# A two-layer retention and convolution trunk: turned keys in the rotating PSUM banks, and value and query/key tiles in turn

## The chip, the cores and the metric

The kernel runs on all 8 cores of one Trainium2 chip. Each core takes two of the 16 sequences, and no core needs anything from another. The metric is the device time of the slowest core, in microseconds (us). Engines are named as in the profile: PE is TensorE's matmuls, PEld its weight loads, DVE VectorE, ACT ScalarE, POOL GpSimd, and SP SyncE, which here only issues DMAs.

## The reference

Two layers, each of the form x <- x + RMSNorm_post(W_out(concat(branch, memory attention) * silu(gate))). Layer 0's branch is a retention with per-head decay in chunks of 128 tokens, layer 1's a gated causal convolution of width 31 with a layer norm. The parts that matter:

```python
D_MODEL, BATCH, SEQ, MEM_LEN = 1024, 16, 2048, 256     # BRANCH_WIDTH 1536, 8 heads of 128 (keys) and 192 (values)
def step(state, qkv):                                  # one chunk of the retention
    scores = jnp.einsum('bihd,bjhd->bhij', qn, kn) * intra[None]
    inner = jnp.einsum('bhij,bjhv->bihv', scores, vn)
    cross = jnp.einsum('bihd,bhdv->bihv', qn, state) * xi[None, :, :, None]
    new_state = state * chunk_decay + jnp.einsum('bjhd,bjhv->bhdv', kn * zeta, vn)
    return new_state, inner + cross
def conv_branch(proj, dw_w, dw_b, ln_g, ln_b):
    glu = u * jax.nn.sigmoid(g)
    y = depthwise_causal_conv(glu, dw_w) + dw_b
    return jax.nn.silu(layernorm(y, ln_g, ln_b)), xq, gate
# in each layer
    h = rmsnorm(x, norm_pre_g[i])
    branch, xq, gate = retention_branch(h @ ret_w_in[j], positions)     # layer 0
    branch, xq, gate = conv_branch(h @ conv_w_in[j], ...)               # layer 1
    xa = memory_attention(xq, mem_k, mem_v)                             # 4 heads, 256 memory rows
    y = jnp.concatenate([branch, xa], axis=-1) * jax.nn.silu(gate)
    x = x + rmsnorm(y @ w_out, norm_post_g[i])
```

## The kernel before

**Tiling.** A core's 4096 tokens are eight groups of T = 512 tokens, four chunks of 128 each. A section is one layer of one group; (0,k) is the retention section of group k and (1,k) its convolution section. `walk` lays them out in the order (0,0), (0,1), (1,0), (0,2), (1,1), and so on to (0,7), (1,6), (1,7). Every engine's program comes from the same walk: `section0`, `section1`, `head_tiles` and `out_proj` call the steps of an engine's class in one fixed order, written out by hand. An engine works through its instructions in that order, and waits on semaphores where another engine must come first.

**A section** starts with tiles of its own input projection (`head_tiles`: 16 in layer 0, 8 in layer 1) while the blocks of the section before get their last treatment (`ln_block`, the layer norm of a convolution block; `ret_out` and `ret_norm`, the last retention step). `out_proj` then makes the output projection of the section before, in four halves (`out_half`), each pair followed by `out_scale`. After it come 16 retention steps s, or 12 convolution blocks cb, and in them the residual of the section before (`residual`), more projection tiles, the scores of the memory attention (`mem_scores`, `mem_exp`) and the norm of the next section's rows: `norm_load` (SyncE loads 128 rows), `norm_square` (ScalarE sums their squares), `norm_row` (GpSimd's power and ScalarE's scaling) and `norm_turn` (TensorE turns them).

**Tiles of the projection.** `value` tiles (8 matmuls of 384 columns) are copied out of PSUM by ScalarE, with a scale (L1366, tile V). `qk` tiles (8 of 512) are rotated by VectorE in two products (L1136, L1139, tile G), which GpSimd then adds (L1548, tile QK). Gates and memory queries (`feature`) are evicted by ScalarE (L1389, yT; L1387, xqT). Of a convolution block `up` and `gate_in` are gated by ScalarE and VectorE (L1398, L1150). Each head pair has one weight for its four value tiles and one for its four query/key tiles.

**PSUM.** It has eight banks. Banks 0 to 2 rotate: `tile_bank` gives the next of them to each projection tile, to each turn of probabilities and to each score of the memory attention. `fill` makes TensorE wait until the bank's last content was read. Bank 3 takes turned tiles, the retention's turned queries and keys (`ret_keys`) and turned outputs; bank 4 takes retention scores, 5 and 7 outputs, 6 the state's update; the output projection uses 4 to 7.

**A retention step.** `ret_keys` turns four 128x128 tiles of QK (L838, ident,QK), ScalarE copies them to qkT (L1490), `ret_scores` multiplies them (L993), VectorE masks the scores, `ret_out` multiplies with values and state (L1008, L1011, L1016), `ret_norm` normalises (ScalarE L1456, after GpSimd's power L1594), `ret_turn` turns the result. The turn of a memory head's probabilities P (L838, ident,P) is copied by ScalarE (L1482, PT).

**Weights.** They come in f32. In (0,0), (0,1) and (1,0) most are loaded in four quarters each into stages in convT by SyncE, cast to bf16 into a slot of WS by ScalarE (L725) or GpSimd (L727), and stored to HBM in bf16. Those in `s_cast` are cast on the way by a DMA that GpSimd issues (`cast`). From then on `w_issue` loads bf16 weights into the three slots WS0 to WS2 (NWS = 3): the load of weight i + 3 is issued when the last tile of weight i is done. SyncE issues all these loads and stores in program order, with `w_issue` at L1635, X at L1688, stage to glu_s at L1778 and the convolution's copies at L1792 and L1795.

**The output norm.** ScalarE squares each output half (L1305), VectorE multiplies it with its gain (L1274, in `out_scale`); in `residual` VectorE adds the two halves' sums (L1281), scales them (L1285), GpSimd takes the power (L1525) and VectorE adds the row (L1291).

## Time and profile before

| | before |
|---|---|
| median of 3 runs (lowest, highest) | 2797.1 us (2796.61, 2809.66) |
| the profiled execution | 2821.36 us |
| its span, on core 5, the slowest | 2819.5 us |
| spans of the eight cores | 2769.4 to 2819.5 us |
| median span, cores 0 to 3 and 4 to 7 | 2785.1, 2794.3 us |
| granted TensorE clock, cores 0 to 3 and 4 to 7 | 0.952, 0.951 of full speed |
| TensorE, VectorE, ScalarE, GpSimd busy | 84%, 43%, 46%, 17% of the span |

The profile shows one execution on its slowest core. Times in it count from the span's start. A line such as L832 is a line of the program, often that of a helper: L832 holds the matmuls of every projection tile, L838 every turn. The releaser behind "<-" is the instruction that ended a wait. Sections can be told apart on TensorE by the first matmul after the statistics of the layer norm or the last retention step; (1,0) lies between 440.3 and 669.0 us, (0,5) between 1624.9 and 1781.7, and (1,4) between 1781.7 and 1945.0.

### The profile page before, as it was taken

The numbers are of one execution on the slowest core, as the hardware profiler recorded it, in microseconds if no ns is written. First come the engines' busy times: TensorE is split into PE (matmuls) and PEld (weight loads), VectorE is DVE, ScalarE is ACT, GpSimd is POOL, SyncE is SP. The second block draws the span as 40 slices with busy tenths as digits, with TensorE's granted clock in tenths as the row PEclk, the third lists the DMA queues.
The fourth block names the chain that finished last, engine by engine and source line by source line (L and its number), as shares of the span: only waits on it lengthen the run. The fifth ranks groups of instructions, "written<-read, shape, count | busy, mean of one in ns | idle before, by whom it ended". The sixth has DMA issues, their size and how long they took to land.

```text
span 2819.5 us, 49448 instructions; the slowest of 8 cores (2769.4 to 2819.5 us)
## 1 busy us (share of the span) xinstructions
PE 2369.3 (84%) x14864; PEld 1136.1 (40%) x14864; DVE 1222.9 (43%) x2970; ACT 1294.0 (46%) x2665; POOL 469.7 (17%) x846
## 2 busy tenths in 40 slices
PE   2778777668988998989988898989988998988885
PEld 1344343223443445434443345434453444433332
DVE  3254252305553267335553257235563257333424
ACT  3465362424463447344463447344463446444342
POOL 2343131111220014001220014001130013100000
PEclk9899899889999999999999999999999999999898
DMA  7985868985448644665447644664537744665653
GB/s 229 264 271 165 228 158 247 241 199 169 152 139 237 199 152 162 203 188 189 143 137 239 195 146 164 193 194 165 180 122 236 212 136 150 206 197 166 214 169 107
DMA packets 205518, 526.11 MB, mean 187 GB/s; under 512 B 24272, under 2 KB 121680, under 8 KB 179408
## 3 DMA queue, kind: packets, MB, share of 16 engines
q1 hardware_dynamic: 195936, 514.73, 58.5%
q0 software_dynamic: 7600, 7.41, 1.9%
q8 instruction: 130, 2.13, 0.3%
q14 instruction: 124, 1.02, 0.1%
q10 hardware_dynamic: 1728, 0.83, 0.1%
HBM read 453.55 MB, written 84.08 MB: 191 GB/s over the span
## 4 chain that ended last, share of the span: by engine, by line
PE 41%; DMA 21%; issue 9%; DVE 9%; ACT 8%; SPq 8%; POOL 3%; ACTq 1%; DVEq 0%; POOLq 0%
PE psum L832 23%; PE psum L1042 12%; DMA glu_s<-stage 12%; SPq L1792 4%; PE psum L838 2%; DMA X<-x 2%; PE psum L935 2%; DMA convT<-conv_w_in 2%; DMA convT<-ret_w_in 1%; DVE G L1139 1%; DVE convT L1173 1%; DMA convT<-ret_w_out 1%; DVE convT L1180 1%; ACT qkT L1490 1%; ACT ON L1456 1%
## 5 line engine op out<-in xcount | busy, mean ns | idle before, releaser
L832 PE MATMUL psum<-hT,WS 128*128 128x512 bf16 x4128 | 1013.2, 396 | 113.1 <-ACT yT L1389 44.0
L832 PEld LDWEIGHTS psum<-hT,WS 128*128 128x128 bf16 x4128 | 398.2, 101 | 633.9 <-issue 243.1
L1042 PE MATMUL psum<-WS,yT 128*128 128x512 bf16 x2048 | 455.3, 383 | 22.7 <-DVE yT L1187 15.8
L832 PE MATMUL psum<-WS,hT 128*128 128x384 bf16 (+1 forms) x2080 | 438.9, 364 | 38.2 <-ACT V L1366 22.8
L1525 POOL TENSOR_TENSOR small<-small,mhalf 128x1 f32<-128x1 f32 x132 | 77.4, 586 | 1412.6 <-DVE small L1285 939.6
L1042 PEld LDWEIGHTS psum<-WS,yT 128*128 128x128 bf16 x2048 | 201.0, 99 | 270.9 <-issue 37.9
L832 PEld LDWEIGHTS psum<-WS,hT 128*128 128x128 bf16 x2080 | 200.9, 100 | 227.7 <-issue 67.8
L1274 DVE TENSOR_TENSOR convT<-psum,gpost 128x512 f32<-128x512 f32 x128 | 88.5, 691 | 442.6 <-ACT junk L1305 441.8
L1548 POOL TENSOR_TENSOR QK<-G 128x512 bf16<-128x512 f32 x128 | 170.5, 1337 | 444.3 <-DVE G L1139 443.3
L1389 ACT ACTIVATE yT<-psum 128x512 bf16<-128x512 f32 x256 | 151.1, 597 | 159.7 <-PE psum L832 159.4
L1150 DVE SCALAR_TENSOR_TENSOR stage<-z,psum 128x512 bf16<-128x512 f32 x96 | 66.0, 687 | 352.7 <-ACT z L1398 352.7
L1305 ACT ACTIVATE junk<-psum 128x512 bf16<-128x512 f32 x128 | 76.4, 597 | 286.2 <-PE psum L1042 285.4
L935 PE MATMUL psum<-G,CW 128*32 128x512 bf16 x3072 | 195.9, 400 | 8.0 <-DMA CW<-cw_s 8.0
L1398 ACT ACTIVATE z<-psum 128x512 f32<-128x512 f32 x96 | 57.2, 596 | 261.5 <-PE psum L832 261.5
L1470 ACT ACTIVATE P<-psum,small 128x256 bf16<-128x256 f32 x256 | 119.8, 480 | 41.4 <-DVE small L1200 41.2
L1305 ACT ACTIVATE hb<-X 128x1024 bf16<-128x1024 f32 x68 | 72.3, 1063 | 142.0 <-DMA X<-x 109.4
L1366 ACT ACTIVATE V<-psum,zs 128x192 bf16<-128x192 f32 x256 | 93.1, 417 | 90.8 <-PE psum L832 90.7
L1456 ACT ACTIVATE ON<-psum,small 128x192 bf16<-128x192 f32 x256 | 116.7, 509 | 34.4 <-POOL small L1594 34.4
L1136 DVE TENSOR_TENSOR G<-psum,cosb 128x512 f32<-128x512 f32 x128 | 88.0, 687 | 98.4 <-PE psum L832 98.3
L1441 ACT ACTIVATE ab<-convT,lnb,lng 128x512 bf16<-128x512 f32 x96 | 78.0, 812 | 102.4 <-DVE convT L1180 99.8
L725 ACT ACTIVATE WS<-convT 128x1024 bf16<-128x1024 f32 (+1 forms) x56 | 55.5, 997 | 141.6 <-DMA convT<-conv_w_in 66.5
L1195 DVE TENSOR_REDUCE small<-psum 128x2 f32<-128x512 f32 x128 | 87.8, 686 | 75.3 <-PE psum L962 75.3
(97 smaller groups left out, 2751.5 us busy)
## 6 DMA issues: line engine op xcount, KB each, us to landing
WS<-wo_s SPq DMA_DIRECT2D x60, 1024.0 KB, 6.3
WS<-wfm_s SPq DMA_DIRECT2D x52, 1024.0 KB, 7.5
G<-glu_s SPq DMA_DIRECT2D x384, 135.0 KB, 3.8
WS<-wug_s SPq DMA_DIRECT2D x42, 1024.0 KB, 6.1
X<-x SPq DMA_DIRECT2D x64, 512.0 KB, 7.5
X<-xm_s SPq DMA_DIRECT2D x64, 512.0 KB, 6.6
WS<-wqk_s SPq DMA_DIRECT2D x28, 1024.0 KB, 6.0
CW<-cw_s SPq DMA_DIRECT2D x96, 256.0 KB, 4.7
```

The source lines that it names most:

```text
L832: ins = t.matmul(out, lhsT=l, rhs=r, start=(i == 0), stop=(i == len(pairs) - 1))
L935: ins = t.matmul(psum[32 * q:32 * q + 32, b, :], lhsT=CWb[cb % 3][:, q, i, :], rhs=G[:, cb % 3, q, 4 * i:4 * i + T], start=(i == 0), stop= ...
L1042: ins = t.matmul(bank(b), lhsT=yT[:, OUT_ROWS[8 * h + i], h_cols(c)], rhs=w_tile(w)[:, i, :], start=(h == 0 and i == 0), stop=(h == 1 and ...
L1136: v.tensor_tensor(out=t14, in0=p4, in1=cosb[:, c, :].unsqueeze(1).unsqueeze(1).broadcast_to([128, 4, 2, 64]), op=ALU.mult)
L1274: v.tensor_tensor(out=otmp[c][:, 512 * nb:512 * nb + 512], in0=bank(4 + c), in1=gpost[:, L, 512 * nb:512 * nb + 512], op=ALU.mult).then_in ...
L1305: a.activation(out=out, in_=in_, func=AF.Square, accum_out=accum).then_inc(s_sq, 1)
L1366: ins = a.activation(out=V[hp % 2][:, c, h * DV:(h + 1) * DV], in_=bank(b)[:, h * DV:(h + 1) * DV], func=AF.Copy, scale=zs[:, 2 * hp + h:2 ...
L1389: a.activation(out=yT[:, j - 4, :], in_=bank(b), func=AF.Silu).then_inc(s_free[b], 1)
L1456: ins = a.activation(out=ON[r % 2][:, h * DV:(h + 1) * DV], in_=bank(5 + r % 2 * 2)[:, h * DV:(h + 1) * DV], func=AF.Identity, scale=r_rs[ ...
L1470: ins = a.activation(out=P[c % 2][:, h, :], in_=bank(b)[:, q * MEM:q * MEM + MEM], func=AF.Exp, scale=SCALE, bias=p_nm[c % 2][:, h:h + 1], ...
L1548: p.tensor_tensor(out=QK[hp % 2][:, c, :], in0=t1b[c % 2], in1=t2b[c % 2], op=ALU.add).then_inc(s_qk, 1)
L1792: q.dma_start(out=G[32 * o:32 * o + 32, cb % 3, :, 0:540], in_=glu_s[s, cb].rearrange("(q c) t -> c q t", c=32)[:, :, t0 + o + 1:t0 + o + 541]
```

## The change

1. The first sixteen tiles of (0,k), from k = 2 on, alternate between `value` and `qk`. In k = 0 and 1 each head pair still has four value tiles, then four query/key tiles.
2. Rows for the next section are loaded one step (layer 0) or block (layer 1) earlier. In layer 1 their squares come ahead of the gate's eviction, and their scaling after the third tile of the block.
3. Five more weights are cast by GpSimd's DMAs: ug2 to ug5, which hold the two halves of the convolution's gated input (two DMAs each), and the second feature weight of layer 1, fm1. Six weights are cast in (0,1) (ug2, ug3, ug4, fm1, ug5, fm2), two in (1,0) by `gate_in` (fm3, fm4), and the four output weights as before in `ln_sum`.
4. The turned queries and keys of a retention step take the next of the three rotating banks, not bank 3.
5. The square of the layer norm's mean is made by ScalarE from bank 5, not by VectorE.
6. The sum and scaling of the output norm move from `residual` into `out_scale`, after each chunk's second half, and GpSimd's power with them.

The diff:

```diff
@@ -229,3 +229,5 @@
         hp, i = i // 8, i % 8
-        if i < 4:
+        if k > 1:
+            (e.qk if i % 2 else e.value)(k, hp, i // 2)
+        elif i < 4:
             e.value(k, hp, i)
@@ -253,4 +255,4 @@
             e.mem_scores(0, k, s - 4)
-        if after is not None and 9 <= s < 13:
-            e.norm_load(after[0], after[1], s - 9)
+        if after is not None and 8 <= s < 12:
+            e.norm_load(after[0], after[1], s - 8)
         if before is not None and s < 4:
@@ -361,4 +363,6 @@
             e.ln_sum(k, cb - 2)
-        if after is not None and 5 <= cb < 9:
-            e.norm_load(after[0], after[1], cb - 5)
+        if after is not None and 4 <= cb < 8:
+            e.norm_load(after[0], after[1], cb - 4)
+        if after is not None and 6 <= cb < 10:
+            e.norm_square(after[0], after[1], cb - 6)
         if cb < 8:
@@ -374,7 +378,6 @@
             e.mem_turn(1, k, cb - 1)
-        if after is not None and 6 <= cb < 10:
-            e.norm_square(after[0], after[1], cb - 6)
-            e.norm_row(after[0], after[1], cb - 6)
         if cb >= 4:
             gate(1)
+        if after is not None and 6 <= cb < 10:
+            e.norm_row(after[0], after[1], cb - 6)
         if after is not None and after[0] == 0 and cb in (8, 9):
@@ -664,3 +667,3 @@
                 continue
-            if src[:2] == ("out", 1) or src[:2] == ("fm", 1) and src[2] > 1:
+            if src[:2] == ("out", 1) or src[:2] == ("fm", 1) and src[2] > 0 or src[0] == "ug" and src[1] > 1:
                 s_cast[src] = sem("cast_" + "_".join(str(x) for x in src))
@@ -984,4 +987,5 @@
                         t.wait_ge(s_qk, N.at("qk", (k, hp, c)))
-                        fill(("rk", r), 3)
-                        turned(3, QK[hp % 2][:, c, :], 4).then_inc(s_full[3], 1)
+                        b = tile_bank()
+                        fill(("rk", r), b)
+                        turned(b, QK[hp % 2][:, c, :], 4).then_inc(s_full[b], 1)
 
@@ -1163,5 +1167,2 @@
                         v.wait_ge(*empty(("lm", k)))
-                        v.tensor_tensor(out=VAR[:], in0=MEAN[:], in1=MEAN[:], op=ALU.mult).then_inc(s_ln, 1)
-                        N.up("ln", (k, 0))
-                        v.wait_ge(s_ln, N.at("ln", (k, 0)))
                         v.wait_ge(*full(("lq", k)))
@@ -1276,2 +1277,10 @@
                                             ).then_inc(s_free[4 + c], 1)
+                            if nb == 1:
+                                v.tensor_tensor(out=o_rs[c], in0=o_ss[c][:, 0:1], in1=o_ss[c][:, 1:2], op=ALU.add
+                                                ).then_inc(s_on, 1)
+                                N.up("on", (L, k, c))
+                                v.wait_ge(s_on, N.at("on", (L, k, c)))
+                                v.tensor_scalar(out=o_rs[c], in0=o_rs[c], scalar1=1.0 / D, scalar2=EPS,
+                                                op0=ALU.mult, op1=ALU.add).then_inc(s_ms, 1)
+                                N.up("ms", ("op", L, k, c))
 
@@ -1279,10 +1288,2 @@
                         i = xnum["r", L, k, c]
-                        v.wait_ge(s_sq, N.at("sq", ("op", L, k, 1, c)))
-                        v.tensor_tensor(out=o_rs[c], in0=o_ss[c][:, 0:1], in1=o_ss[c][:, 1:2], op=ALU.add
-                                        ).then_inc(s_on, 1)
-                        N.up("on", (L, k, c))
-                        v.wait_ge(s_on, N.at("on", (L, k, c)))
-                        v.tensor_scalar(out=o_rs[c], in0=o_rs[c], scalar1=1.0 / D, scalar2=EPS,
-                                        op0=ALU.mult, op1=ALU.add).then_inc(s_ms, 1)
-                        N.up("ms", ("op", L, k, c))
                         v.wait_ge(s_xl[i % 3], 16 * (i // 3 + 1))
@@ -1421,3 +1422,4 @@
                         a.wait_ge(*full(("lm", k)))
-                        a.activation(out=MEAN[:], in_=bank(5), func=AF.Copy, scale=1.0 / BW).then_inc(s_free[5], 1)
+                        a.activation(out=MEAN[:], in_=bank(5), func=AF.Copy, scale=1.0 / BW)
+                        a.activation(out=VAR[:], in_=bank(5), func=AF.Square, scale=1.0 / BW).then_inc(s_free[5], 1)
 
@@ -1489,4 +1491,5 @@
                             a.wait_ge(*full(("o", r - 2)))
-                        a.activation(out=qkT[r % 2][:], in_=bank16(3)[:, 0:512].rearrange("p (x t) -> p x t", x=4),
-                                     func=AF.Copy).then_inc(s_free[3], 1)
+                        b = N.full(("rk", r))[0]
+                        a.activation(out=qkT[r % 2][:], in_=bank16(b)[:, 0:512].rearrange("p (x t) -> p x t", x=4),
+                                     func=AF.Copy).then_inc(s_free[b], 1)
 
@@ -1515,2 +1518,6 @@
                         p.dma_start(out=w_dst(w), in_=rows(w_in_d[1], 2 * BW + 512 * w[2], 512)).then_inc(s, 16)
+                    elif w[0] == "ug":
+                        p.dma_start(out=wug_s[w[1]][:, :, 0:256], in_=rows(w_in_d[1], 256 * w[1], 256)).then_inc(s, 16)
+                        p.dma_start(out=wug_s[w[1]][:, :, 256:512], in_=rows(w_in_d[1], BW + 256 * w[1], 256)
+                                    ).then_inc(s, 16)
                     else:
@@ -1570,2 +1577,4 @@
                         cast_quarters(p, 1, ("ug", k, cb // 2), cb % 2 * 2 + 1, 4)
+                        if k == 0 and cb in (1, 3):
+                            cast()
 
@@ -1595,3 +1604,3 @@
                         N.up("rs", r)
-                        if r in (17, 22, 27):
+                        if r in (17, 20, 22, 25, 27, 30):
                             cast()
@@ -1601,4 +1610,6 @@
                             cast()
-                    def residual(self, L, k, c):
-                        power(o_rs[c], 1, ("op", L, k, c))
+                    def out_scale(self, L, k, nb):
+                        if nb == 1:
+                            for c in range(NCH):
+                                power(o_rs[c], 1, ("op", L, k, c))
 
@@ -1630,3 +1641,3 @@
                     if src in s_cast:
-                        q.wait_ge(s_cast[src], 32 if src[0] == "out" and src[3] == 0 else 16)
+                        q.wait_ge(s_cast[src], 32 if src[0] == "ug" or src[0] == "out" and src[3] == 0 else 16)
                     else:
```

TensorE, step 6 of the retention loop of (0,2), with what each first matmul waits for. `bank_free1` is that bank 1 has been read out. The order before:

```order
L832 MATMUL psum<-WS,hT 128x384 [waits bank_free2]
L832 MATMUL psum<-WS,hT 128x384 x7
L838 MATMUL psum<-ident,P 128x128 [waits softmax_prob,bank_free0]
L838 MATMUL psum<-ident,P 128x128 x7
L838 MATMUL psum<-ident,QK 128x128 [waits rotated_tile,bank_free3]
L838 MATMUL psum<-ident,QK 128x128 x3
L962 MATMUL psum<-memkT,xqT 128x256 [waits bank_free1]
L962 MATMUL psum<-memkT,xqT 128x256
L832 MATMUL psum<-WS,hT 128x512 [waits bank_free2]
L832 MATMUL psum<-WS,hT 128x512 x7
```


The same place after the change:

```order
L997 MATMUL psum<-qkT 128x128 [waits bank_free0,bank_free4]
L997 MATMUL psum<-qkT 128x128
L835 MATMUL psum<-WS,hT 128x384 [waits bank_free0]
L835 MATMUL psum<-WS,hT 128x384 x7
L841 MATMUL psum<-ident,P 128x128 [waits softmax_prob,bank_free1]
L841 MATMUL psum<-ident,P 128x128 x7
L841 MATMUL psum<-ident,QK 128x128 [waits rotated_tile,bank_free2]
L841 MATMUL psum<-ident,QK 128x128 x3
L965 MATMUL psum<-memkT,xqT 128x256 [waits bank_free0]
L965 MATMUL psum<-memkT,xqT 128x256
L835 MATMUL psum<-WS,hT 128x512 [waits bank_free1]
L835 MATMUL psum<-WS,hT 128x512 x7
```


One more tile now draws from banks 0 to 2: the turned queries and keys wait for bank 2, no longer for bank 3, and the query/key tile of 128x512, which had bank 2 where the turn of probabilities had bank 0, now has bank 1, as that turn does.

TensorE, the first tiles of (0,2), with the numbers of the weight slots (WS0 to WS2). The order before:

```order
L832 MATMUL psum<-WS1,hT1 128x384 [waits bank_free7,bank_free1]
L832 MATMUL psum<-WS1,hT1 128x384 x7
L832 MATMUL psum<-WS2,hT1 128x512 [waits ws_in2,bank_free2]
...
L832 MATMUL psum<-WS0,hT1 128x384 [waits bank_free0]
L832 MATMUL psum<-WS0,hT1 128x384 x7
L832 MATMUL psum<-WS1,hT1 128x512 [waits ws_in1,bank_free1]
```

And after:

```order
L835 MATMUL psum<-WS1,hT1 128x384 [waits bank_free7,bank_free0]
L835 MATMUL psum<-WS1,hT1 128x384 x7
L835 MATMUL psum<-WS2,hT1 128x512 [waits bank_free1]
L835 MATMUL psum<-WS2,hT1 128x512 x7
L835 MATMUL psum<-WS0,hT1 128x384 [waits ws_in0,bank_free2]
L835 MATMUL psum<-WS0,hT1 128x384 x7
L835 MATMUL psum<-WS1,hT1 128x512 [waits ws_in1,bank_free0]
```

Before, four query/key tiles (WS2) and four value tiles (WS0) stand between the last tile of the weight in slot WS1 and the first that needs the next weight in that slot. After, one query/key tile and one value tile do.

ScalarE in (1,0), blocks 6 and 7. hb,small is `norm_square`, hb<-X,small `norm_row`, z the first half of a gate of the convolution, yT a gate of the mixer. The order before:

```order
L1398 ACTIVATE z<-psum 128x512 [waits bank_full1,bank_free2]
L1305 ACTIVATE hb,small<-X 128x1024 [waits bank_full0,x_in0,square_sum]
L1333 ACTIVATE hb<-X,small 128x1024 [waits rstd]
L1389 ACTIVATE yT<-psum 128x512 [waits bank_full2]
L1410 ACTIVATE convT<-psum,dwb 128x512 [waits bank_full4]
L1417 ACTIVATE ysq<-psum,dwb 128x512 [waits ln_sum_done]
L1398 ACTIVATE z<-psum 128x512 [waits bank_full1,bank_free0]
L1305 ACTIVATE hb,small<-X 128x1024 [waits bank_full0,x_in1,square_sum]
```

And after:

```order
L1306 ACTIVATE hb,small<-X 128x1024 [waits bank_full1,x_in0,square_sum]
L1399 ACTIVATE z<-psum 128x512 [waits bank_full0,bank_free1]
L1390 ACTIVATE yT<-psum 128x512 [waits bank_full1]
L1334 ACTIVATE hb<-X,small 128x1024 [waits rstd]
L1411 ACTIVATE convT<-psum,dwb 128x512 [waits bank_full4]
L1418 ACTIVATE ysq<-psum,dwb 128x512 [waits ln_sum_done]
L1306 ACTIVATE hb,small<-X 128x1024 [waits bank_full2,x_in1,square_sum]
L1399 ACTIVATE z<-psum 128x512 [waits bank_full0,bank_free2]
L1390 ACTIVATE yT<-psum 128x512 [waits bank_full1]
L1334 ACTIVATE hb<-X,small 128x1024 [waits rstd]
```

The square of a row comes ahead of z and not behind it, and the row's scaling behind yT; the load that it waits for (x_in0, x_in1) is issued one block earlier.

## Rows read from the trace of the kernel before

**Rows 1.** The page, busy time of each engine, with its share and instructions

```profile
PE 2369.3 (84%) x14864; PEld 1136.1 (40%) x14864; DVE 1222.9 (43%) x2970; ACT 1294.0 (46%) x2665; POOL 469.7 (17%) x846
```

**Rows 2.** Windows: stretch, us, busy PE PEld DVE ACT POOL, clock, DMA share, GB/s

```profile
250.50:440.30 189.80, 150.65 (x873) 78.36 (x872) 80.26 (x229) 89.42 (x194) 59.01 (x103) 0.91 0.70 183
440.30:669.00 228.70, 162.11 (x989) 69.08 (x990) 47.68 (x112) 74.56 (x140) 23.23 (x30) 0.86 0.82 225
1624.90:1781.70 156.80, 140.32 (x862) 73.75 (x861) 102.41 (x259) 90.79 (x196) 44.20 (x84) 0.99 0.44 149
...
sum 974.60, PE 880.95 PEld 390.99 DVE 285.58 ACT 378.46 POOL 34.96; mean PE 146.83 PEld 65.17 DVE 47.60 ACT 63.08 POOL 5.83
```

**Rows 3.** TensorE's waits in (1,0): us, times, longest; then a timeline row

```profile
PE psum L832 <- POOL WS L727: 17.3, 2, 10.4
PE psum L832 <- ACT yT L1389: 14.9, 3, 6.2
PE psum L832 <- DVE stage L1150: 13.5, 2, 7.1
...
477.77 8.63 PE L832 MATMUL psum<-hT,WS 128*128 128x512 bf16 x32 [6.88 <-POOL WS L727]
```

**Rows 4.** ScalarE's waits in (1,0)

```profile
ACT WS L725 <- DMA convT<-conv_w_in: 62.5, 8, 16.4
```

**Rows 5.** Timelines of ScalarE and SyncE, and TensorE's waits, in (1,4)

```profile
1896.96 1.06 ACT L1305 ACTIVATE hb<-X 128x1024 bf16<-128x1024 f32 x1 [5.30 <-DMA X<-x]
...
1889.40 0.38 SPq L1688 DMA_DIRECT2D X<-x  x1
...
1902.13 0.38 SPq L1688 DMA_DIRECT2D X<-x  x1
...
PE psum L832 <- ACT yT L1389: 6.3, 3, 3.1
```

**Rows 6.** Timelines at the head of (1,4); VectorE's waits in (0,5)

```profile
1834.46 1.28 DVE L1291 SCALAR_TENSOR_TENSOR X<-convT,small,X 128x1024 f32<-128x1024 f32 x1 [0.81 <-POOL small L1525]
...
1839.64 0.59 PE L962 MATMUL psum<-memkT,xqT 128*128 128x256 bf16 x2 [4.05 <-ACT P L1470]
...
DVE X L1291 <- POOL small L1525: 4.0, 4, 1.2
```

**Rows 7.** Timelines of TensorE and ScalarE in the retention loop of (0,5)

```profile
1735.42 1.89 PE L832 MATMUL psum<-WS,hT 128*128 128x512 bf16 x8
...
1740.83 1.89 PE L832 MATMUL psum<-WS,hT 128*128 128x512 bf16 x8
...
1744.19 0.33 PE L838 MATMUL psum<-ident,ON 128*128 128x128 bf16 x3 [0.98 <-ACT qkT L1490]
...
1746.36 1.89 PE L832 MATMUL psum<-WS,hT 128*128 128x512 bf16 x8
...
1741.73 0.91 ACT L1456 ACTIVATE ON<-psum,small 128x192 bf16<-128x192 f32 x2 [0.64 <-POOL small L1594]
1742.54 1.02 ACT L1482 ACTIVATE PT<-psum 128x1024 bf16<-128x1024 bf16 x1
```

**Rows 8.** Timelines and VectorE's window at the head of (0,5); loads of wqk_s

```profile
1644.09 10.05 PE L832 MATMUL psum<-WS,hT 128*128 128x384 bf16 x40 [2.53 <-ACT V L1366]
...
1632.30:1667.10 34.80, 32.72 (x51) 0.95 0.54 192
...
1640.61 1.75 DVE L1180 TENSOR_TENSOR convT<-convT,RSTD 128x512 f32<-128x512 f32 x1
...
1643.22 0.68 DVE L1180 TENSOR_TENSOR convT<-convT,RSTD 128x512 f32<-128x512 f32 x1
...
DMA to landing us min/median/max: 4.7/6.3/8.6
```

**Rows 9.** The DMA view, 340 to 440 us: packets, MB, share; a line's landing

```profile
q0 software_dynamic: 3120, 3.15, 23.4%
...
wfm_s<-conv_w_in POOLq DMA_DIRECT2D x3, 1024.0 KB, 20.1
```

## The prediction

> **What bounds the kernel now.** The busy line of the page comes first: TensorE works 84% of the span, ScalarE and VectorE under half [rows 1]. So nothing but TensorE's own waits and its clock can give time back, and the question is where its 16% of idle time lies. For that I cut the span into its sections (one layer of one group of 512 tokens) and read busy time, granted clock and DMA share of each [rows 2]. I write (0,k) and (1,k) for the retention and convolution section of group k. The six sections (1,1) to (1,6) take 974.6 us, 162.4 on average. Section (1,0), which does the same work, takes 228.7 us at a clock of 0.86, and (0,1) takes 189.8 where a later one takes 156.8. These two still turn f32 weights into bf16 on the way: that is the first place. The second is the waits that come back in each (1,k), the third the retention loop and the first sixteen tiles of each (0,k), which the change rearranges.
>
> **Part by part.** The sum is made against the profiled execution, 2821.4 us (span 2819.5). The median of the runs, 2797.1, is 24 us lower; I take the same difference off it.
>
> *A. Five more weights are cast by GpSimd's DMAs.* In (1,0) TensorE waits 17.3 us for the cast engine GpSimd, 14.9 for ScalarE's gates and 13.5 for VectorE's gated blocks [rows 3]. The last two are one cause: ScalarE stands 62.5 us, in eight waits, before casts whose f32 stage has not landed, and what TensorE needs is queued behind it [rows 4]. All eight belong to weights of this layer, and only the last stage of the first feature weight stays. Against the mean of its siblings (1,0) has 228.7 - 162.4 = 66 us too much. What stays of it: the wait of 6.9 us for that feature weight, with 8.63 us for 32 matmuls where 7.1 is usual (1.6 more) [rows 3], and some 4 us of other late loads, 12 in all. **A = -54.** The cover that could be missing is ScalarE's: it then has free time. Bounds: -66, and -35 if the casts that are issued at the start of the section hold the stage up.
>
> *B. Rows for the next section are loaded one block earlier, and squared ahead of a gate's eviction.* In (1,4) the first square waits 5.30 us for its row, whose load stands in SyncE's queue behind the convolution's copies [rows 5]. TensorE pays for it later: 6.3 us in three waits for ScalarE's gates, the longest 3.1 [rows 5]. After a long wait the clock falls to its lower level, as in the 32 matmuls of [rows 3] that lose 1.6 us. One block is some 8 us, more than the 5.30. But SyncE's queue itself runs late (the second row is issued at 1902.13, 12.7 us after 1889.40 [rows 5]), so the third and fourth row should still come up to 3 us late, which costs TensorE about 1 us. So 5 of the 6.3 and 2 us of slow matmuls go, 7 a section; what is late next is the load of the convolution's copies. Six sections: **B = -42** (from -57 to -12). In the (0,k) the earlier load is hidden already: 0.
>
> *C. The output norm's sums move ahead, into the scaling of the last half.* Before a residual VectorE stands 0.81 us for GpSimd's power at the head of (1,4), and 4.0 us in four waits, up to 1.2, at the head of the loop in (0,5) [rows 6]. At the head of (1,k) only the first lies on the path, since TensorE's 4.05 us wait for ScalarE's exponentials begins there [rows 6]; the others end before a gate's eviction that comes later anyway. 8 times 0.8 is 6. In (0,k) the same stall delays the first steps of the loop by the longest of them, 1.2 us in seven sections, 8. The sums now stand between two scalings, where VectorE waits about 1 us for TensorE in any case. **C = -15** (-25 to 0). The squared mean made by ScalarE, not VectorE, saves VectorE 0.7 us while it is idle: 0.
>
> *D. The turned keys take a bank of the rotating three.* Fewer waits at first sight: TensorE's wait for bank 3 ends, and the turn of 0.23 us can run ahead of the copy of the keys. But the scores right behind need that copy all the same, so only about 1.3 us a section come back. The price is in the order shown above: with one more tile in the rotation, the query/key tile behind a turn of probabilities now has the turn's own bank. In the trace that tile starts at 1740.83, and ScalarE ends that bank's copy (1742.54, 1.02 us) at 1743.56, since it stands behind the normalising of 1741.73 that waits for GpSimd [rows 7]. The tile would start 2.8 us later. TensorE's later wait until 1744.19 for the same engine swallows 1 us, and 1.7 remain. The next query/key tile has the bank of the value tile just ahead of it, and waits for that one's copy: about another 0.5, an estimate. So 2.2 us for a pair of steps. I carry it through once more: from the end of a query/key tile (1735.42 and 1.73 of its own) to the normalising it feeds, at 1741.73, are 4.6 us [rows 7], the copy 1.8, the tile 1.8, the rest of the step and the next tile's wait 4.9: 13.1 us a pair, where the trace has 10.9 (1735.42 to 1746.36 [rows 7]). There are four pairs a section; the third and fourth meet ScalarE already full, 1.0 and 0.7. Sum 6.1. Waits of 2.5 to 3 us are also such after which the clock fell in half of the cases I looked at: 1.5 a section. 6.1 + 1.5 - 1.3 = 6.3, in eight sections: **D = +50** (from -25, if the tiles behind lose nothing and the old waits go, to +90).
>
> *E. Value and query/key tiles in turn, k from 2.* TensorE waits 2.53 us here for ScalarE, and again at the second output half, at 1667.1, for VectorE's last gated block [rows 8]. That one is the bound: from 1632.3 on VectorE is busy 32.72 of 34.8 us [rows 8]. In turn, it starts some 3 us sooner (the first query/key tile is the second tile, not the fifth). Against it: every tile's addition on GpSimd now falls beside the layer norm, and one such product took 1.75 us beside it where 0.68 is usual [rows 8]; three more of them are 3.2 us. And the second query/key weight, loaded into the slot that the first value weight leaves, is asked for two tiles (3.0 us) after its load is issued, not eight: such loads took 4.7 to 8.6 us, 6.3 in the middle [rows 8]. TensorE then waits 3.3 us where the old 2.53 was. The output half starts when VectorE is through, about 1 us later than now. **E = +6** (six sections; -15 to +25).
>
> On this the Trainium skill speaks against the change: GPSIMD Engine Reference, Specifications, says that GpSimd's way to the SBUF is shared with VectorE and contended when a VectorE instruction has two SBUF inputs, as the layer norm's products have. The trace agrees, by 1.75 against 0.68 us.
>
> *F. Section (0,1) carries the casts.* Three DMAs of 1 MB took 20.1 us each to land, and their queue used 23.4% of the DMA engines' time over 100 us, 7.8 us apiece [rows 9]. Three more in that section, four of them with rows half as long, make the weight loads there later: **F = +5** (0 to +20).
>
> Sum: -54 - 42 - 15 + 50 + 6 + 5 = **-50**, so 2771 for the profiled execution and **2747** for the median.
>
> **Rivals.**
> R1, the bank costs nothing (chance 0.2): if the copy of the probabilities comes early once TensorE is ahead, D is zero. For it: ScalarE has gaps before the value tiles. Against it: its copy hangs on GpSimd's result, not on its own load [rows 7]. 2797 - 100 = 2697.
> R2, section (1,k) hangs on its DMA chain (0.15): rows come no earlier, as SyncE's queue waits for the landing of each gated block (for it: 12.7 us between two issues [rows 5]; against it: a whole block is gained ahead of the queue). B is -12: 2777.
> R3, the casts crowd (0,1) and the stage at the head of (1,0) (0.07): A is -35, F +20: 2797 - 50 + 34 = 2781.
> R4, slower (0.08): each new wait in the (0,k), four a section, takes the clock down not for one tile but for several. TensorE's clock in these is 0.99 now, and it stands at 0.86 in (1,0), where such waits are many [rows 2]. If each costs 4 us of slow matmuls, not 0.4, that is 3.6 x 4 x 8 = 115 us: 2862, slower. It decides from 1.6 us more per wait on (50 / 32). For it: waits of 2.5 to 3 us are just the size after which the clock fell. Against: an ordinary one cost 1 to 1.7 us and then it rose again.
> That the change doesn't do what it says can be excluded for the order; it is fixed in the program.
>
> **How the numbers follow.** My sum has 0.5, with 2725 to 2775 as its own range; R1 0.2, R2 0.15, R3 0.07, R4 0.08. The range goes from 2692 to 2790: it takes in R1 to R3 and leaves out R4 and the ends of R1. A measurement of this kernel tells about 0.5% (14 us) from no change. Faster than 2783 are my sum, R1, most of R2 and half of R3: 0.82. Within 0.5%: 0.10. Slower: 0.08.
>
> **What would show it.** A: (1,0) 170 to 178 us, no ScalarE casts in it but those of the first feature weight. B: (1,k) near 155, squares without waits of over 3 us for their row. C: no wait for GpSimd before the residuals; TensorE's 4.05 down to about 3.3. D: in (0,k) waits of 2.5 to 3 us before the query/key tiles that follow a turn of probabilities, released by ScalarE's copy of them, and (0,k) 5 to 8 us longer. E: a wait of about 3 us for the weight load before the tenth tile. F: (0,1) between 190 and 205. I am wrong if (0,k) gets shorter (D), if (1,k) keeps its 162 (B), or if (1,0) stays over 190 (A).

## The result and the profile after

| | before | after |
|---|---|---|
| median of 4 runs (lowest, highest) | 2799.8 us (2796.6, 2809.7) | 2862.1 us (2857.2, 2867.6) |
| ratio to before | 1 | 1.0217 (95% interval 1.0183 to 1.0251) |
| the profiled execution's span, slowest core | 2819.5 us | 2858.1 us |
| spans of the eight cores | 2769.4 to 2819.5 us | 2827.0 to 2858.1 us |

The change makes the kernel 2.2% slower, where the forecast had it 1.8% faster. Of the experiments below the ratio to the kernel before, measured on the same chip, is given and no time, since in some executions half of the chip ran at a lower granted clock and the ratios leave those executions out.

The busy line of the page of after, which answers to [rows 1]. This core's trace lacks 257 of the matmul records, so that below the rows of after are those of core 0 (span 2853.3 us), whose trace has them all:

```profile
PE 2336.8 (82%) x14607; PEld 1138.8 (40%) x14864; DVE 1224.3 (43%) x2962; ACT 1294.0 (45%) x2663; POOL 484.5 (17%) x845
```

Windows of after by section (core 0), with the columns of [rows 2]: (0,1), (1,0), (0,5), then the sums of the six sections (0,2) to (0,7) and of (1,1) to (1,6):

```profile
253.90:446.20 192.30, 152.32 (x873) 78.47 (x874) 79.55 (x229) 90.06 (x194) 67.17 (x110) 0.92 0.81 196
446.20:660.10 213.90, 156.03 (x988) 67.80 (x989) 47.76 (x112) 65.57 (x130) 14.29 (x22) 0.87 0.85 204
1647.40:1813.10 165.70, 140.79 (x861) 73.53 (x859) 102.59 (x258) 91.36 (x197) 47.25 (x84) 0.99 0.41 143
...
sum 1005.90, PE 853.76 PEld 445.26 DVE 615.55 ACT 548.77 POOL 282.41; mean PE 142.29 PEld 74.21 DVE 102.59 ACT 91.46 POOL 47.07
...
sum 956.10, PE 871.10 PEld 389.69 DVE 285.55 ACT 381.64 POOL 34.01; mean PE 145.18 PEld 64.95 DVE 47.59 ACT 63.61 POOL 5.67
```

The same sum over (0,2) to (0,7) in the kernel before:

```profile
sum 944.50, PE 845.88 PEld 443.52 DVE 613.24 ACT 544.55 POOL 265.88; mean PE 140.98 PEld 73.92 DVE 102.21 ACT 90.76 POOL 44.31
```

The six (0,k) cost 61 us more, the six (1,k) only 18.5 less where 42 were forecast, and (1,0), forecast at 174 us, takes 214. To compare kernels I use the mean length of a section over all cores whose trace has every matmul record (six of the eight). These are worked out from the traces. Between kernels of the same code in a section they scatter by about 0.5 us in the mean of the (0,k), 0.8 in that of the (1,k), 4 in (1,0) (after and e1) and 5.5 in (0,1) (e3 and e4):

| kernel | ratio to before (95%) | (0,1) | (1,0) | mean (0,k), k 2 to 7 | mean (1,k), k 1 to 6 |
|---|---|---|---|---|---|
| before | 1 | 178.2 | 227.7 | 157.6 | 161.1 |
| after | 1.0217 (1.0183, 1.0251) | 192.7 | 216.7 | 167.8 | 158.5 |
| e1, after with the turned keys in bank 3 | 0.9943 (0.9914, 0.9972) | 183.0 | 220.9 | 158.6 | 158.1 |
| e2, turned keys in the rotation alone | 1.0329 (1.0250, 1.0408) | 183.2 | 227.5 | 169.3 | 161.5 |
| e7, e2 with the turn in bank 3 | 1.0014 (0.9989, 1.0039) | 174.6 | 228.2 | 158.1 | 161.5 |
| e9, tiles in turn alone | 1.0029 (0.9993, 1.0064) | 175.0 | 227.4 | 157.9 | 161.6 |
| e3, rows alone | 0.9965 (0.9919, 1.0011) | 171.4 | 229.7 | 157.5 | 160.3 |
| e4, rows and stores first | 0.9826 (0.9769, 0.9884) | 176.9 | 219.3 | 157.8 | 153.8 |
| e10, stores first alone | 0.9799 (0.9760, 0.9837) | 175.8 | 218.9 | 157.7 | 153.8 |
| e8, e4 with the sums | 0.9792 (0.9730, 0.9853) | 175.3 | 219.2 | 158.9 | 152.7 |
| e5, casts alone | 1.0068 (1.0029, 1.0106) | 185.3 | 227.2 | 157.7 | 161.9 |
| e6, e5 with the casts of (1,0) spread | 1.0031 (1.0008, 1.0055) | 187.4 | 214.7 | 157.8 | 161.4 |
| e13, e10 with the casts | 0.9867 (0.9830, 0.9904) | 183.1 | 207.2 | 157.9 | 153.9 |
| e14, e13 spread | 0.9803 (0.9779, 0.9827) | 181.8 | 201.4 | 158.0 | 154.0 |
| e15, e14 with fewer in (0,1) | 0.9849 (0.9812, 0.9886) | 184.7 | 205.8 | 157.9 | 154.2 |
| e11, after with two edits | 0.9781 (0.9745, 0.9818) | 186.0 | 204.5 | 158.7 | 153.1 |
| e12, e11 without the casts | 0.9818 (0.9784, 0.9852) | 174.6 | 220.8 | 159.4 | 152.9 |
| e16, after with three edits | 0.9754 (0.9728, 0.9780) | 182.2 | 198.9 | 157.8 | 152.8 |

In the table "rows" is part 2 of the change, "casts" part 3, "the sums" parts 5 and 6, and "stores first" an order of SyncE's queue that is shown below.

### The profile page after: what moved, and what is told of

Same layout as the page of the kernel before. It is cut to its first block, busy times and chain, and to the rows that moved or that the text cites. A ratio compares the mean times of both kernels' runs of the same rounds, so it can differ in the third digit from the quotient of the medians.

```text
span 2858.1 us, 49009 instructions; the slowest of 8 cores (2827.0 to 2858.1 us)
## 1 busy us (share of the span) xinstructions
PE 2336.8 (82%) x14607; PEld 1138.8 (40%) x14864; DVE 1224.3 (43%) x2962; ACT 1294.0 (45%) x2663; POOL 484.5 (17%) x845
## 4 chain that ended last, share of the span: by engine, by line
PE 43%; DMA 21%; issue 9%; DVE 8%; ACT 7%; SPq 7%; POOL 3%; ACTq 1%; DVEq 0%; POOLq 0%
PE psum L835 25%; PE psum L1046 12%; DMA glu_s<-stage 11%; SPq L1803 3%; PE psum L938 2%; DMA WS<-wfm_s 2%; DMA convT<-ret_w_in 2%; DMA WS<-wo_s 1%; PE psum L841 1%; DVE G L1143 1%; DVE convT L1174 1%; POOL small L1600 1%; DMA convT<-ret_w_out 1%; ACT PT L1484 1%; ACT ON L1458 1%
## 5 line engine op out<-in xcount | busy, mean ns | idle before, releaser
L835 PE MATMUL psum<-hT,WS 128*128 128x512 bf16 x3951 | 958.2, 389 | 127.1 <-DMA WS<-wfm_s 34.2
L835 PE MATMUL psum<-WS,hT 128*128 128x512 bf16 (+1 forms) x2032 | 452.5, 375 | 142.8 <-ACT PT L1484 56.2
L1140 DVE TENSOR_TENSOR G<-psum,cosb 128x512 f32<-128x512 f32 x128 | 88.2, 689 | 178.2 <-PE psum L835 161.0
L1240 DVE BATCH_NORM_STATS2 small<-psum 128x6 f32<-128x192 f32 x256 | 79.8, 354 | 136.8 <-PE psum L1015 135.1
L1084 DVE TENSOR_TENSOR hT<-psum,gains 128x1024 bf16<-128x1024 bf16 x68 | 83.1, 1222 | 112.2 <-PE psum L841 111.7
```

The costliest lines, as they stand in the source:

```text
L835: ins = t.matmul(out, lhsT=l, rhs=r, start=(i == 0), stop=(i == len(pairs) - 1))
L1140: v.tensor_tensor(out=t14, in0=p4, in1=cosb[:, c, :].unsqueeze(1).unsqueeze(1).broadcast_to([128, 4, 2, 64]), op=ALU.mult)
```

## The experiments

### The bank: e1, e2, e7

Timelines of TensorE and then ScalarE in after's (0,5), at the first turn of probabilities, which answer to [rows 7]:

```profile
1752.80 0.61 PE L841 MATMUL psum<-ident,P 128*128 128x128 bf16 x8
...
1757.25 1.89 PE L835 MATMUL psum<-WS,hT 128*128 128x512 bf16 x8 [2.88 <-ACT PT L1484]
...
1755.28 0.91 ACT L1458 ACTIVATE ON<-psum,small 128x192 bf16<-128x192 f32 x2 [1.02 <-POOL small L1603]
1756.09 1.02 ACT L1484 ACTIVATE PT<-psum 128x1024 bf16<-128x1024 bf16 x1
```

The query/key tile needs the bank of the turn, and ScalarE copies that out at 1756.09, behind the normalising that waits for GpSimd. TensorE's waits in (0,5), longest in total first (us, times, longest), after:

```profile
PE psum L835 <- ACT PT L1484: 9.2, 4, 2.9
PE psum L835 <- ACT V L1367: 8.0, 8, 2.4
PE psum L997 <- ACT qkT L1493: 1.5, 2, 1.2
```

and before:

```profile
PE psum L838 <- ACT qkT L1490: 8.0, 8, 1.8
PE psum L832 <- ACT V L1366: 2.5, 1, 2.5
```

e1 takes this part alone out of the changed kernel (TensorE's side of the edit; ScalarE's copy reads bank 3 to match):

```diff
-                        b = tile_bank()
-                        fill(("rk", r), b)
-                        turned(b, QK[hp % 2][:, c, :], 4).then_inc(s_full[b], 1)
+                        fill(("rk", r), 3)
+                        turned(3, QK[hp % 2][:, c, :], 4).then_inc(s_full[3], 1)
```

> The changed kernel with the turned keys back in bank 3 and all else kept. Theory (bank): the waits of 1.8 to 2.8 us before the query/key tiles behind a turn of probabilities, and those of 0.4 to 0.6 us for a value tile's copy, come from the one more tile in the rotation. Without it (0,k) falls from 167.8 us (mean of k from 2, all cores) to 159, the time by 60 us to about 2802, ratio to before 1.00. Rival (alternation): it is the value and query/key tiles in turn that carry a shift into the loop: (0,k) stays over 164 and the ratio over 1.015.

(0,k) fell by 9.2 us to 158.6 and (0,1) by 9.7: 65 us in seven sections. Of the 9.2 us, 7.3 are idle time of TensorE (25.1 to 17.8 us a section) and 1.9 are matmuls that take less, at a granted clock of 0.986 where after has 0.976. The ratio fell by 2.7 points, some 77 us; 9 of the other 12 lie in (0,0), which scatters by 8 us between kernels of the same code there. The alternation of value and query/key tiles is not the cause. e2 puts the same part, alone, into the kernel before:

> The kernel before with the turned keys in the rotating banks and nothing else changed. Theory (bank): (0,k) from 157.6 to about 166.5 us, (0,1) also 8 longer, sum 60 us, ratio 1.021; the section (1,k) stays at 161. Rival (the bank hurts only together with the other parts, as ScalarE and VectorE run later there): (0,k) under 161, ratio under 1.01.

It costs 11.7 us in each (0,k), more than was expected of e2 and more than the 9.2 in company. Idle time of TensorE rises from 16.5 to 24.2 us a section (7.7), and the matmuls take 4.0 more, while the granted clock falls from 0.983 to 0.958. The waits cost about the same as in the changed kernel; the clock costs twice as much, and why is open. e7 keeps the turned keys in the rotation and, in layer 0, gives the turn of probabilities the bank that they left:

```diff
-                        b = tile_bank()
+                        b = tile_bank() if L else 3
                         fill(("pt", L, k, c), b)
```

> The turned keys in the rotating banks as in e2, and in layer 0 the turn of probabilities in bank 3, so that the rotation is as long there as before. Theory (the tile behind the turn has the turn's own bank): the waits of 1.8 to 2.8 us for ScalarE's copy of the probabilities go; those of 0.4 to 0.6 for a value tile's copy may stay. (0,k) from e2's 169.3 to 161, (before: 157.6), ratio 1.010 to before. Rival (the turned keys themselves cost, since their bank frees late behind ScalarE's work): (0,k) over 166.

The loss is gone to within 0.5 us, the clock is back at 0.988, and the rival falls: the turned keys cost nothing in the rotation by themselves. e7 undoes two things at once, the longer rotation and the place of the turn in it; that the query/key tile pays by waiting for the turn's bank is what the waits by name show (9.3 us a section in after, 9.6 in e2, none in e7). There is no gain either. The longest of TensorE's waits in e7's (0,5) show that the old ones only changed their place:

```profile
PE psum L832 <- ACT V L1367: 4.9, 6, 2.5
PE psum L994 <- ACT qkT L1492: 3.6, 6, 1.3
PE psum L1043 <- DVE yT L1188: 3.1, 1, 3.1
PE psum L838 <- DVE yT L1267: 3.0, 3, 1.2
```

### The tiles in turn: e9

> The kernel before with only the value and query/key tiles in turn, k from 2. Theory (the output half waits for VectorE's last gated block either way): the new waits among the sixteen tiles (2.5, 0.7 and 2.2 us for ScalarE's value copies where there was one of 2.5) are given back at the second output half, whose wait falls from 2.7 to 0.6: (0,k) within 0.5 us of before's 157.6, ratio 0.999 to 1.001. Rival (the forecast's E): (0,k) 158.6, 6 us, ratio 1.002.

(0,k) is 157.9, 0.3 over before and inside the scatter. In its trace the waits among the sixteen tiles are 5.8 us a section where they were 2.8, and that at the second output half 0.8 where it was 2.7 (means of the six sections). So the theory's waits come, and only two thirds of them are given back: idle time rises by 1.3 us a section. The length stays because the matmuls take 1.0 us less, at a granted clock of 0.990 where before has 0.983; what raised it was not tried.

VectorE's slow products at the head of a section, 1.75 us each, are six where there were four. In all (0,k) of the two traces every slow one, 360 of them on six cores, overlaps an addition of GpSimd (QK), and none of the 504 others, of 0.68 us, does. That bears out the Trainium skill's rule (GPSIMD Engine Reference, Specifications).

### The rows and SyncE's queue: e3, e4, e10, e8

> The kernel before with the next section's rows loaded one block earlier and squared ahead of the gate's eviction. Theory (queue): TensorE's waits for ScalarE's gates go (4.3 us a section (1,k)), and the weight load before the thirteenth feature tile, which stands in SyncE's queue behind a wait for the landing of a gated block, takes back about 2: (1,k) from 161.1 to 158.5, six sections, 16 us, ratio 0.994. Rival (the gain of the forecast): the late weight load is due to the other parts, (1,k) near 156 and ratio 0.988.

Rows alone give 0.8 us a section, which can't be told from nothing. The rows do come earlier: ScalarE's waits for them in (1,4) are 4.1 us where they were 17.6. But TensorE now has a new wait there. Of its waits the longest is for the exponentials, 8.5 us as before; next comes a weight:

```profile
PE psum L833 <- DMA WS<-wfm_s: 5.5, 1, 5.5
```

Before had 6.3 us for ScalarE's gates in its place [rows 5]. Both the row and the weight are loads in SyncE's queue, which issues in order. Its longest wait in (1,4) of the kernel before:

```profile
SPq L1786 <- DMA glu_s<-stage: 40.8, 8, 8.9
```

SyncE stands 40.8 of 163 us until stored blocks have landed (40.4 in e3), and everything behind, rows and weights, stands with it. The edit of e10 (and, with the rows, of e4) moves one step of the walk:

```diff
-        if cb + 3 < 12:
-            e.glu_load(k, cb + 3)
         if cb < 4:
             e.mem_scores(1, k, 2 * cb + 1)
...
         if cb < 8:
             e.glu_store(k, 4 + cb)
+        if cb + 3 < 12:
+            e.glu_load(k, cb + 3)
```

> As e3, and SyncE's program issues the store of a gated block ahead of the load that waits for the block before it to land, not behind it. Theory (queue): SyncE needs some 8.2 us a block (5 of landing, 3 of issues), as long as TensorE; with the landing beside other work its queue runs ahead, the weight load is issued in time, and (1,k) falls to 155, ratio 0.986 to before. Rival (DMA engines, busy 0.67 there, are the limit): the load lands late all the same, (1,k) stays within 1 us of e3.

> The kernel before with the store of a gated block ahead of the wait for the block before it to land, and the rows as before. Theory (queue): SyncE's queue was what brought the rows late; once it runs ahead they come in time though they are asked for no earlier, and the weight load too: (1,k) from 161.1 to 155, ratio 0.987. Rival (the rows must also be asked for one block earlier): TensorE's waits for ScalarE's gates stay, (1,k) over 158, ratio over 0.992.

Both reach 153.8 us: the order of SyncE's queue is the whole gain, 7.3 us a section and 9 in (1,0), and loading the rows earlier adds nothing. One of SyncE's waits in e10's (1,4), then the two that TensorE has there (core 1):

```profile
SPq L1786 <- DMA glu_s<-stage: 7.9, 3, 5.0
...
PE psum L962 <- ACT P L1470: 8.6, 4, 4.0
PE psum L832 <- DVE stage L1150: 1.6, 2, 1.3
```

The wait for landing falls from 40.8 to 7.9 us, and TensorE's waits for gates and for the weight are both gone. e8 adds the sums and the squared mean to e4:

> e4 and, on top of it, the output norm's sums in the scaling of the last half and the squared mean made by ScalarE. Theory: 0.6 us at the head of each (1,k) (TensorE's wait for the exponentials was 4.04 us before and 3.41 after), nothing in (0,k): (1,k) 153.2, (0,k) 157.8, time 4 us below e4, ratio to before 0.982. Rival (the forecast's C): 1.2 us in each (0,k) too, 13 us in all. Rival (slower): the sums put VectorE's scaling of the next chunk off by 0.3 us each, and the first tiles behind it start later: 5 us more than e4.

(1,k) gains 1.1 us and (0,k) loses 1.1: nothing in the sum. The (0,k) follow neither the theory, which had no change there, nor the forecast's C, which had a gain. Of the loss 0.4 us is idle time, where TensorE waits 0.8 us a section for VectorE's masked scores (ST) and e4 does not, and the rest are slower matmuls.

### The casts: e5, e6, e13, e14, e15

> The kernel before with the five more casts by GpSimd's DMAs and nothing else changed. Theory (DMA engines): in (1,0) they had 187 us of work before (0.82 of 228.7) and 181 after, so the section can give back little: (1,0) from 228 to 217, with new waits for the first feature weight, a weight load of the output projection and the convolution's copies, and (0,1) 3 to 6 us longer. Time -8 us, ratio 0.997. Rival (the forecast's A, another part took the gain away): (1,0) under 190, ratio 0.985.

Alone, the casts give (1,0) 0.5 us and cost (0,1) 7, so that neither the rival's 40 us nor the theory's 11 came. TensorE's waits in after's (1,0), which answer to [rows 3], are now mostly for data:

```profile
PE psum L835 <- POOL WS L730: 18.8, 1, 18.8
PE psum L938 <- DMA CW<-cw_s: 15.6, 3, 10.0
PE psum L965 <- ACT P L1472: 7.8, 4, 3.3
PE psum L835 <- DMA WS<-wfm_s: 7.4, 2, 5.4
PE psum L1046 <- DMA WS<-wo_s: 5.2, 1, 5.2
```

The first is GpSimd's cast of the first feature weight, which itself waits for its stage to land, as its timeline below shows. The gate waits (ACT yT) are gone here, while e5 still has 12.2 us of them in (1,0) (core 0); which other part of the change took them was not tried.

The DMA view over (0,1) and (1,0), 406 us of after, then 418 us of before (packets, MB, share of the engines' time; q0 holds GpSimd's DMAs, q1 SyncE's):

```profile
q1 hardware_dynamic: 26780, 68.26, 55.9%
q0 software_dynamic: 16672, 12.58, 26.8%
```

```profile
q1 hardware_dynamic: 36520, 78.43, 63.7%
q0 software_dynamic: 7312, 7.34, 12.5%
```

Fewer bytes move, and the engines work longer: 0.827 x 406.2 = 336 us against 0.762 x 418.5 = 319. The five weights took q0 from 52 to 109 us, 11.3 each. q1 fell only from 267 to 227 us, 7.9 each. The way through the stage is 3 MB a weight (2 read in f32, 1 stored), an estimated 10.2 us at q1's 267 us for 78.4 MB; but it leaves the weight in its slot, while one that a DMA casts into HBM has still to be loaded. The same view lists four loads WS<-wug_s in after and none before, and six WS<-wfm_s for five. The casts relieve ScalarE and GpSimd, not the DMA engines. They also come in bursts, since nothing that GpSimd waited for is left between them. GpSimd's timeline in after, at the head of (1,0):

```profile
438.26 0.87 POOL L1518 DMA_DIRECT2D wfm_s<-conv_w_in  x1 [0.25 <-issue]
...
451.40 1.73 POOL L1518 DMA_DIRECT2D wfm_s<-conv_w_in  x2 [0.26 <-issue]
...
500.80 1.04 POOL L730 CAST WS<-convT 128x1024 bf16<-128x1024 f32 x1 [38.33 <-DMA convT<-conv_w_in]
...
527.70 3.87 POOL L1527 DMA_DIRECT2D wo_s<-conv_w_out  x5
```

The two issued from 451.4 on took 25.6 and 39.1 us to land. The Trainium skill (DMA: Bandwidth & Descriptors, Anatomy of one DMA) fits a DMA from GpSimd as 2.0 us and its bytes over 436,000 a microsecond, by which 1 MB would be an estimated 4.4 us. The measurement here is far above it, and it decides. e6 spreads the six casts of (1,0):

```diff
-                        if k == 0 and cb in (1, 3):
-                            cast()
...
-                        if k == 0 and cb in (0, 2, 4, 6):
+                        if k == 0 and cb in (0, 1, 3, 5, 7, 9):
+                            p.wait_ge(*full(("cv", k, cb)))
                             cast()
```

> As e5, but the six casts of (1,0) are spread: GpSimd waits for the convolution blocks 0, 1, 3, 5, 7 and 9 before them, where e5 issues two while the first tiles run and five DMAs within 4 us after. Theory (burst): what delays the copies and weights in (1,0) is that these DMAs come together; spread, the wait of 19 us for the first feature weight and that of 10 us for the convolution's copies go, (1,0) falls to 200, time 17 us below e5, ratio 0.991. Rival (the DMA engines' total work is the bound, whenever it is issued): (1,0) within 4 us of e5's.

(1,0) falls by 12.5 us to 214.7, short of the 200 expected, and the sum of (0,1) and (1,0) is 4 us under before's. That does not show in the ratio, 1.0031 where 0.991 was expected. The next two add e10's order.

> The kernel before with the store ahead of the wait (e10) and the five more casts as the change has them. In e5 the casts alone gave (1,0) nothing. Theory (two queues in a row: the casts took away ScalarE's waits, and SyncE's queue was late next): with e10's order the section falls to 206 where e10 has 218.9, (0,1) rises from 175.8 to 185, together 4 us less than e10, ratio 0.978. Rival (the casts do no good by themselves, e11's 204.5 us come from the rows or the sums): (1,0) within 4 us of e10's 218.9, ratio 0.983 or more.

> As e13, and the six casts in (1,0) are spread over the convolution blocks as in e6. Theory (burst): the casts issued while the first tiles run hold up the stage of the first feature weight (TensorE waited 21 us in e5 and e11, 8 in e6); (1,0) from 206 to 190, the rest as e13, ratio 0.972. Rival (the engines' total DMA work binds): (1,0) over 200.

e13's (1,0) is 207.2, 20 us under e5's: SyncE's queue was late next, and only with it mended do the casts show in (1,0), by 11.7 us against e10, of which (0,1) takes back 7. e14's is 201.4: spreading is worth 5.8 more, not 16. The ratios don't confirm these gains: both fall short of what was expected, and e13's 0.9867 and e14's 0.9803 are no better than e10's 0.9799, which was taken on another chip. What the casts are worth with the queue in order, 4 to 12 us by the sections of (0,1) and (1,0), thus rests on the traces alone. TensorE's longest wait in (1,0), in e13 (core 1):

```profile
PE psum L832 <- POOL WS L727: 21.0, 1, 21.0
```

and in e14 (core 1), where the copies' waits grew instead (16.5 us in e13):

```profile
PE psum L935 <- DMA CW<-cw_s: 20.4, 5, 7.7
...
PE psum L832 <- POOL WS L727: 6.1, 1, 6.1
```

e15 moves one cast more from (0,1) to (1,0):

```diff
-                        if r in (17, 20, 22, 25, 27, 30):
+                        if r in (17, 20, 22, 25, 28):
...
-                        if k == 0 and cb in (0, 1, 3, 5, 7, 9):
+                        if k == 0 and cb in (0, 1, 2, 4, 5, 7, 9):
```

> As e14, with five casts in (0,1) and seven in (1,0), the last of (0,1) one step later. Theory (each cast costs the section it lies in about 8.6 us of its DMA engines, and (0,1) pays some 2 of it): (0,1) from 186 to 183, (1,0) 2 us longer, no difference in the time. Rival (it is the casts that end by the stage loads of (0,1) which keep ScalarE waiting, 8 us before the last output step): (0,1) back to 178, ratio 0.969.

(0,1) does not fall (184.7), (1,0) rises by 4.4: neither the theory nor the rival holds. In e13 to e15 TensorE waits 7 to 8 us late in (0,1) for ScalarE's copy of the state, where before had 2.6; which load that hangs on is open.

### Together: e11, e12, e16

e11 is the changed kernel with the edits of e7 and e10, e12 that without the casts, and e16 the changed kernel with the bank undone, e10's order and e6's spreading.

> The whole change, with two edits: in layer 0 the turn of probabilities goes to bank 3, and SyncE stores a gated block ahead of the wait for the one before it to land. Theory (both causes stand by themselves): the first gives back 9.2 us in each (0,k) and some 8 in (0,1), the second 5 in each (1,k): mean (0,k) 158.5, (1,k) 153.5, ratio to before 0.984, that is 2.1% under before's 1.0217 of the changed kernel, 3.8 points lower. Rival (the rotation is still one tile longer in the first steps, and the queue meets the casts): ratio over 0.995.

> e11 without the five more casts by GpSimd's DMAs (these weights go through ScalarE and GpSimd again). Theory (the casts only move work onto DMA engines that are busy anyway: 309 us of work in (0,1) and (1,0) before, 338 after): (0,1) 176 against e11's 183, (1,0) the same within 4 us, time 7 us below e11, ratio 0.982. Rival (the casts help once ScalarE is the late one): (1,0) 8 us or more longer than e11's and the time not lower.

> The whole change with three edits: the turned keys back in bank 3, the store ahead of the wait for the block before it, the casts of (1,0) spread. Theory: the three causes add up, mean (0,k) 158.6, (1,k) 153, (1,0) 200, (0,1) 183, ratio to before 0.976, 4.6 points under the changed kernel's. Rival (what one edit gives, the next no longer can, since the spread casts and the earlier stores meet in the same DMA engines): ratio 0.980 or more, no better than e8 or e14.

e11 is 2.2% faster than before, with the means of the (0,k) and (1,k) as expected. e12 refutes what I expected of it: with the order mended the casts take 16.3 us from (1,0) and cost (0,1) 11.4. By the sections that is 5 us of gain, but the two ratios' intervals overlap. e16 does what its theory said, 0.9754: the three edits add up. Its ratio is the lowest of all kernels here, 4.5% under the changed one's.

## Why the prediction was wrong, point by point

Direction, time and range missed. The 2862 us of R4 is the measured time by luck, not by R4's mechanism: it wanted 4 us of slow matmuls for each of four waits a section, where the sum has 0.4, and decides from 1.6 us more per wait on. e1 shows 1.9 us a section in the changed kernel and e2 4.0, that is 0.5 and 1.0 per wait. The time comes from a dearer D and from A and B, which gave far less than forecast.

- **A** (-54) failed, and cost most. I counted TensorE's waits for ScalarE, VectorE and GpSimd as gone and took the mean sibling as floor. [rows 2] held the warning: a DMA share of 0.82 over 228.7 us is 188 us of work for all 16 DMA engines, more than the 174 forecast. In e5 the bytes of (1,0) fall from 51 to 43 MB and the work stays, 188 us where it was 189 (means of six cores): the new casts cost more per byte, and TensorE's waits only changed their names. Measured: -0.5 alone, and -7 (e1) to -11 (after) beside the other parts; what those add was not tried apart. R3 saw the crowd but priced it at 19 us.
- **B** (-42) failed in its "what is late next", which put the rest at 1 us a section. SyncE's queue sets both rows and weights, so 4.4 us of gate waits a section became 4.8 for a weight (e3, means of six sections; the 6.3 of [rows 5], which the sum was built on, was a long case). R2 named this queue, with the 12.7 us between two issues as its sign [rows 5], and its -12 is nearer the measured -5. But R2 held that the rows come no earlier, and they do: it is the weight behind them that comes late. That both would come in time with another order I did not see: e10 gives -7.3 a section.
- **C** (-15) had the right sign in (1,k), -1.1 a section for 0.8, and the wrong one in (0,k), +1.1 for -1.2 (e8). The new wait for VectorE's masked scores explains about 0.4 of it, the rest is open.
- **D** (+50) was right in place and releaser: waits of 2.8, 2.5, 2.2 and 1.8 us (means of the six sections) for ScalarE's copy of the turn, and the old waits for the copy of the keys down from 8.0 to 1.5. Its size was 6.3 a section in eight; measured 9.2 in six and 9.7 in (0,1), 65 us, and in (0,0) nothing that can be told from its scatter. Mis-sized were the waits: less those that go they were to cost 6.1 - 1.3 = 4.8 us a section, and cost 7.3 (e1). TensorE waits 2.2 and 1.8 us in the third and fourth pair, whose cost I had at 1.0 and 0.7, and the waits for value tiles' copies grow too, from 4.8 to 7.4. The clock's term, 1.5, was near its 1.9 in the changed kernel; only in e2 is it 4.0. R1 fell.
- **E** (+6) measured +2 (0.3 in six sections), inside the scatter. The wait for the weight before the tenth tile was 0.4 to 0.9 us, not 3; two more slow products, not three. Idle time alone rose by 1.3 a section, close to the forecast's 1, and faster matmuls, which were not forecast, gave 1.0 of it back.
- **F** (+5) measured +7 in e5 and e13 and +11 in e11 against e12, with a scatter of 5.5 in that section.

With the measured sizes, A -11, B -5, C 0, D +65, E +2, F +7, the sum is +58. The sections of the table differ by +49 in all between before and after, the medians of the slowest core by 62: the signs and the order of the parts are safe, the last 10 us are not.

## What to carry to other kernels

Before a wait of a compute engine is booked as gain, multiply the DMA share by the section's length, and doubt a forecast that goes under that product. It is no fixed number: for (1,0) it lay between 180 and 197 us in all these kernels, and spreading the same casts took it from 188 to 180 (e5, e6). But no (1,0) was shorter than it. When a weight changes its way, count every transfer of both ways. On a queue that issues in order, put what is ready ahead of the wait for a landing; here one moved step is worth 2.0%. In a rotation of banks look at which tile inherits the bank of the slowest reader, and move that one reader out.

## What was not expected of the hardware

- A cast by GpSimd's DMA took 11.3 us of the 16 DMA engines' time for a weight of 1 MB in bf16, where giving up the way through the stage saved 7.9; the eight DMAs of the casts issued in after's (1,0) took 8.1 to 45.7 us to land.
- VectorE's product of two f32 tiles of 128x512 took 1.75 us when an addition of GpSimd overlapped it, and 0.68 otherwise (before and e9, at the head of the (0,k)).
- Waits of 0.4 to 2.8 us spread over the retention loop took the mean granted clock of a section from 0.983 to 0.958 (e2), and it was back at 0.988 when the four longest were gone (e7). In the changed kernel nearly the same waits took it only from 0.986 to 0.976 (e1, after).
